# Gate, up and down weights cast to the bfloat16 scratch by DRAM-to-DRAM transfers during the first tile's input products

### Which function is being tuned?

```python
h = rmsnorm(x, g_pre_mix)
z = h @ w_in                                   # 1024 x 2560
u, zq, zf, zi, zg = split(z)                   # 512 columns each
y_pool = pool_mix(u, ...)                      # windowed means, per-group map
o = hgrn_run(S0, q, k, v, logf)                # gated recurrence, 4 heads x 128
y_mix = concat([y_pool, rmsnorm(o) * silu(zg)]) @ w_out
x = x + rmsnorm(y_mix, g_post_mix)
h2 = rmsnorm(x, g_pre_ffn)
f = (silu(h2 @ w_gate) * (h2 @ w_up)) @ w_down # 1024 x 2816, twice, and 2816 x 1024
x = x + rmsnorm(f, g_post_ffn)
```

### What does the change do?

The 11 `wgu` blocks and the 6 `wdn` pieces are cast from the float32 weights straight to the bfloat16 scratch, by DMAs that GpSimd issues: the `wgu` ones one every 7 items from the first tile's gates on, the `wdn` ones one every 9 items from the first gate product of tile 1 on. They stand in seven groups, each with a semaphore. Tiles, the first too, load these blocks only from the scratch (LR on SyncE), and their stores fall away; `win` and `wout` are handled as before. Three small output stores of tile 0 (SO, UO) stand earlier in the list. The semaphores that this needs are won by sharing: those of the output stores, of two kinds of transposing DMAs, and of unused ring slots.

```diff
-        ("UH", 2), ("A", 0, 0), ("OY", 1, 3), ("W", 2, "v", 2), ("W", 2, "g", 2), ("S", 0, 0, 0), ("S", 0, 0, 1),
+        ("UH", 2), ("A", 0, 0), ("OY", 1, 3), ("W", 2, "v", 2), ("W", 2, "g", 2), ("S", 0, 0, 0), ("S", 0, 0, 1), ("UO", 0), ("SO", 0, 0), ("SO", 0, 1),
...
-def stored_at(key):
-    return 2 if key in (("wgu", 1), ("wgu", 3)) else 1
+AHEAD = [[("wgu", 0)], [("wgu", 1)], [("wgu", 2), ("wgu", 3)], [("wgu", 4), ("wgu", 5), ("wgu", 6)],
+         [("wgu", 7), ("wgu", 8), ("wgu", 9), ("wgu", 10)], [("wdn", (0, 0)), ("wdn", (0, 1)), ("wdn", (0, 2))],
+         [("wdn", (1, 0)), ("wdn", (1, 1)), ("wdn", (1, 2))]]
+AHEAD_GROUP = {key: g for g, keys in enumerate(AHEAD) for key in keys}
+
+
+def with_casts(items, first, step, keys):
+    out, at = [], items.index(first)
+    for i, it in enumerate(items):
+        out.append(it)
+        if i >= at and (i - at) % step == 0 and keys:
+            out.append(("PC", keys.pop(0)))
+    return out
...
-        cast = rep <= stored_at(key)
+        cast = rep == 1 and key not in AHEAD_GROUP
         ins.setdefault(free, []).append(("LD" if cast else "LR", n))
-        if rep == stored_at(key):
+        if cast:
             ins.setdefault(max(begin[n] + 1, items.index(("NK", 1, 0))), []).append(("ST", n))
...
-    out = plan_start()
-    out += plan_a(1, NT) + plan_b(1, NT)
+    out = with_casts(plan_start(), ("GB", 1, 0), 7, [key for keys in AHEAD[:5] for key in keys])
+    out += with_casts(plan_a(1, NT), ("G", 1, 0), 9, [key for keys in AHEAD[5:] for key in keys]) + plan_b(1, NT)
...
+            elif k == "PC":
+                h.dma_start(out=scratch(it[1]), in_=source(it[1])).then_inc(ahead[AHEAD_GROUP[it[1]]], 16)
...
-                    h.dma_start(out=y_d[r0:r0 + 128, :], in_=x_of(t, j)).then_inc(st_y[t % 3][j], 16)
+                    q.wait_ge(st_y[j], 16 * (t - 1))
+                    h.dma_start(out=y_d[r0:r0 + 128, :], in_=x_of(t, j)).then_inc(st_y[j], 16)
...
             elif k == "LR":
                 n = it[1]
-                m = kept[blocks[n][0]]
+                key = blocks[n][0]
                 free_home(q, n)
-                q.wait_ge(st_ring[home[m]], 16 * store_no[m])
+                if key in AHEAD_GROUP:
+                    g = AHEAD_GROUP[key]
+                    q.wait_ge(ahead[g], 16 * len(AHEAD[g]))
+                else:
+                    q.wait_ge(st_ring[home[kept[key]]], 16 * store_no[kept[key]])
                 h.dma_start(out=part(n), in_=scratch(blocks[n][0])).then_inc(ld_ring[home[n]], 16)
```

More of the change, by code:

```diff
@@ L654, in build_program, with turned @@
     ld_x = [[sem(f"ld_x{i}_{j}") for j in range(4)] for i in range(3)]
-    st_y = [[sem(f"st_y{i}_{j}") for j in range(4)] for i in range(3)]
-    ld_ring = [sem(f"ld_ring{i}") for i in range(NSLOT)]
+    st_y = [sem(f"st_y{j}") for j in range(4)]
+    ahead = [sem(f"ahead{g}") for g in range(len(AHEAD))]
+    ld_ring = [sem(f"ld_ring{i}") for i in range(NHOME)]
     ld_cast = [sem(f"ld_cast{i}") for i in range(NHOME)]
     st_ring = [sem(f"st_ring{i}") for i in range(NHOME)]
-    n1t_dma = [sem(f"n1t_dma{j}") for j in range(4)]
+    n1t_dma = [sem(f"n1t_dma{j}") for j in range(2)]
     n2t_dma = [sem(f"n2t_dma{j}") for j in range(4)]
-    tl_dma = [sem(f"tl_dma{j}") for j in range(4)]
+    tl_dma = [sem(f"tl_dma{j}") for j in range(2)]
+    def turned(t, j, first):
+        return 16 * (2 * (t - first) + j // 2 + 1)
     nk_dma = sem("nk_dma")
@@ L805, in rows_ready @@
         if dma1(t):
-            q.wait_ge(n1t_dma[j], 16 * (t - 3))
+            q.wait_ge(n1t_dma[j % 2], turned(t, j, 4))
         else:
@@ L1010, in tensor_program @@
                 if dma2(t):
-                    q.wait_ge(tl_dma[j], 16 * (t - 2))
+                    q.wait_ge(tl_dma[j % 2], turned(t, j, 3))
                 else:
@@ L1383, in vector_program @@
                     if dma2(prev[1]):
-                        q.wait_ge(tl_dma[prev[2]], 16 * (prev[1] - 2))
+                        q.wait_ge(tl_dma[prev[2] % 2], turned(prev[1], prev[2], 3))
                     else:
@@ L1652, in sync_program @@
                 h.dma_start_transpose(out=actT_p[:, :, j * 128:(j + 1) * 128], in_=xn[xn_of[("N1C", t, j)]][:, :]).then_inc(
-                    n1t_dma[j], 16)
+                    n1t_dma[j % 2], 16)
             elif k == "N2T" and dma2(it[1]):
@@ L1669, in sync_program @@
                 h.dma_start_transpose(out=yT_p[:, 4:8, j * 128:(j + 1) * 128], in_=yhg_of(t, j)[:, :]).then_inc(
-                    tl_dma[j], 16)
+                    tl_dma[j % 2], 16)
             elif k == "XL":
@@ L1676, in sync_program @@
                     elif t > 3:
-                        q.wait_ge(st_y[t % 3][j], 16 * x_turn(t - 3))
+                        q.wait_ge(st_y[j], 16 * (t - 3))
                     r0 = (t - 1) * TT + j * 128
@@ L1706, in sync_program @@
         q.wait_ge(S["st_ys"], 16)
-        for t in range(max(NT - 2, 1), NT):
-            for j in range(4):
-                q.wait_ge(st_y[t % 3][j], 16 * x_turn(t))
+        for j in range(4):
+            q.wait_ge(st_y[j], 16 * (NT - 1))
+        for g in range(len(AHEAD)):
+            q.wait_ge(ahead[g], 16 * len(AHEAD[g]))
         q.wait_ge(S["st_last"], 128)
```

### What does the profiler show before the change?

One profiled execution on the slowest core, in us unless ns is written; L12 is line 12 of the kernel. 1 busy time (PEld: TensorE's weight loads), 2 busy tenths in 40 slices (PEclk: granted clock), 3 DMA queues, 4 the chain that ended last, 5 costly groups with the idle time before them and its releaser, 6 DMA issues.

```text
span 2820.0 us, 43781 instructions; the slowest of 8 cores (2804.9 to 2820.0 us)
## 1 busy us (share of the span) xinstructions
PE 2721.1 (96%) x13838; PEld 1277.5 (45%) x14112; DVE 1539.3 (55%) x2263; ACT 948.5 (34%) x2273; POOL 697.6 (25%) x1351
## 2 busy tenths in 40 slices
PE   5878998999999999999999999999999999999998
PEld 2434444444444444444444444444444444444443
DVE  5464454646556465555646456564645646564422
ACT  3634322333333333323333332333333333333211
POOL 4431221412223131221313122131312213131100
PEclk8999999999999999999999999999999999999999
DMA  9396698675656757575675767668576756755553
GB/s 192 118 203 148 158 219 232 166 238 170 215 172 199 204 155 238 170 229 167 188 206 167 225 172 228 170 176 218 155 243 163 226 168 183 226 156 197 153 203 117
DMA packets 256283, 531.08 MB, mean 188 GB/s; under 512 B 183983, under 2 KB 186893, under 8 KB 208826
## 3 DMA queue, kind: packets, MB, share of 16 engines
q1 hardware_dynamic: 243162, 469.53, 56.2%
q0 software_dynamic: 12896, 58.72, 8.9%
HBM read 452.86 MB, written 59.34 MB: 182 GB/s over the span
## 4 chain that ended last, share of the span: by engine, by line
PE 90%; DMA 3%; DVE 3%; issue 2%; ACT 1%; POOL 1%; DVEq 0%; SPq 0%; POOLq 0%; ACTq 0%
PE psum L1032 41%; PE psum L1046 21%; PE psum L886 11%; PE psum L1017 8%; PE psum L892 7%; DMA xb<-x 1%; DMA wgu_s<-ring 1%; DVE fb L1314 1%; DMA ring<-w_in 1%; DVE hT L1427 0%; PE psum L974 0%; DMA ring<-w_down 0%; PE psum L962 0%; PE psum L989 0%; DMA actT<-xn 0%
## 5 line engine op out<-in xcount | busy, mean ns | idle before, releaser
L1032 PE MATMUL psum<-actF,ring 128*128 128x512 bf16 x5430 | 1222.9, 380 | 22.9 <-DVE hT L1427 6.3
L1032 PEld LDWEIGHTS psum<-actF,ring 128*128 128x128 bf16 x5568 | 536.1, 98 | 636.1 <-issue 24.2
L1046 PE MATMUL psum<-ring,hT 128*128 128x512 bf16 x2765 | 631.7, 379 | 3.7 <-DVE fb L1443 1.0
L1427 DVE TENSOR_TENSOR hT<-sgate,psum 128x512 bf16<-128x512 bf16 x352 | 241.6, 687 | 653.6 <-PE psum L1032 640.0
L1201 ACT ACTIVATE sgate<-psum 128x512 bf16<-128x512 f32 (+1 forms) x374 | 214.8, 574 | 820.7 <-PE psum L1032 808.9
L1046 PEld LDWEIGHTS psum<-ring,hT 128*128 128x128 bf16 x2816 | 274.8, 98 | 334.0 <-issue 4.8
L1477 POOL TENSOR_SCALAR stat<-stat 128x1 f32<-128x1 f32 (+1 forms) x260 | 71.3, 274 | 1247.0 <-ACT junk L1160 680.5
L886 PE MATMUL psum<-actT,ring 128*128 128x512 bf16 x1504 | 354.6, 382 | 3.9 <-DVE actT L1260 1.5
L886 PEld LDWEIGHTS psum<-actT,ring 128*128 128x128 bf16 x1536 | 150.5, 98 | 184.6 <-issue 7.8
L892 PE MATMUL psum<-ring,actT 128*128 128x512 bf16 x931 | 218.9, 382 | 3.8 <-DMA ring<-w_in 2.1
L1314 DVE RECIPROCAL fb<-tE 128x512 f32<-128x512 f32 (+1 forms) x68 | 216.5, 3184 | 6.4 <-DVE tE L1299 6.2
(11 more groups left out here) (199 smaller groups left out, 2404.5 us busy)
## 6 DMA issues: line engine op xcount, KB each, us to landing
ring<-wgu_s SPq DMA_DIRECT2D x163, 1024.0 KB, 6.5
ring<-win_s SPq DMA_DIRECT2D x70, 1024.0 KB, 6.5
ring<-wdn_s SPq DMA_DIRECT2D x60, 1024.0 KB, 5.8
xb<-x SPq DMA_DIRECT2D x64, 512.0 KB, 10.2
ring<-wout_s SPq DMA_DIRECT2D x30, 1024.0 KB, 5.5
y<-xb POOLq DMA_DIRECT2D x60, 512.0 KB, 10.2
ring<-wdn_s SPq DMA_DIRECT2D x30, 768.0 KB, 4.9
ring<-w_gu POOLq DMA_DIRECT2D x11, 1024.0 KB, 14.6
```

Of the source, the lines that this page charges most:

```text
L1032: ins = h.matmul(bank(it)[:, 0:T], sv[:, 0 if k == "G" else 1, kc, lo:lo + 128], actF_of(t)[:, kc, 0:T], start=(kc == 0), stop=(kc == 7))
L1046: ins = h.matmul(bank(key)[0:P, :], hT_of(t)[:, fc, j * 128:j * 128 + P], sv[:, f, :], start=(fc == 0), stop=(fc == NFC - 1))
L1427: h.tensor_tensor(hT_of(t)[:, fc, 0:T], sgate[g % 2][:, 0:T], bank(it)[:, 0:T], ALU.mult).then_inc(S["u_hm"], 1)
```

### What were the times without the change?

| what | value |
|---|---|
| time, median of 3 runs | 2820.25 us (2819.84 to 2821.99) |
| the profiled execution, its own time | 2821.84 us |
| span of the slowest core in it | 2820.0 us (cores 2804.9 to 2820.0) |
| TensorE (PE) busy | 2721.1 us, 96% |
| VectorE, ScalarE, GpSimd busy | 55%, 34%, 25% |
| chain that ended last | PE 90%, DMA 3%, DVE 3%, issue 2% |
| PE busy in each 170 us from 560 us on (to 1240 us) | 169.1 us |
| PE busy from 0 to 70 us | 40.55 us, DMA share 0.97 |
| `w_gu` casts into buffers | 13, the first issued at 145.9 us |
| `w_down` casts into buffers | 6, issued from 284.5 to 367.6 us |

### What was predicted before the run?

From about 560 us on TensorE was taken to bound the kernel, so only the first 500 us could move. From 2820.3 us, 12 us of gains off and 3 us of cost added gave 2811 us, range 2803 to 2821.

### What happened to the run time?

Run time went up by 2.5%.

| | before | after |
|---|---|---|
| median | 2820.05 us (4 runs, 2816.09 to 2821.99) | 2890.68 us (4 runs, 2889.99 to 2891.38) |
| ratio | | 1.0252, 95% interval 1.0235 to 1.0270: slower |
| span of the slowest core in the profile | 2820.0 us | 2888.2 us |
| first gate product of the start | 161.6 us | 246.5 us |
| first output product of tile 2, of tile 3 | 290.6, 485.0 us | 374.4, 553.1 us |

The last two lines place the change. The start takes 85 us longer up to the gate products; between the output products of tile 2 and of tile 3 there are 178.7 us instead of 194.3, so 15.6 us come back; from there to the end the traces run in parallel (68.2 us apart at tile 3's output products, 68.2 us at the end).

A forecast was written before the change was run, and what follows sets the result against it.

The forecast's parts named there:

- 12 us back near 350 to 465 us: Sum of gains in the first 500 us: 3.7 us down-product wait, 7 us near 400 us, about 1 us of clock.
- 3 us lost in the start: Charge for slower x and first stores beside the casts, and for eleven more GpSimd DMA issues, in the start.
- The second casts and stores of two gate and up blocks near 400 us: Removing them lets tile 4's x load out some 10 us earlier and land faster: 7 us back, about 1 us of clock.
- the wait for the down weights: First down products' wait for a casting load, 13.45 us on the chain, would go; TensorE stood idle 3.7 us of it.
- eleven casts ... about 6 us a block, 67 us in all: DMA engine time added in the start, from the software queue's 182 us of all engines on 31.46 MB.
- most fits: Most of the casts' 67 us fits into free DMA time before the gate products begin near 160 us.
- The free time named: DMA engines have 30 us free from 70 to 120 us, and the next 40 us are as empty.
- GpSimd's issues: Eleven more DMAs of 0.6 us between gate and norm steps of the start; 3 us charged together with slower x and stores.
- the strongest way to a loss: Casts saturate DMA from 60 to 200 us, tile 2's x and gate/up blocks come late; 15 us lost gives 2823 us.

### Why was the prediction wrong?

The prediction forecast 2811 us from 2820: 12 us back near 350 to 465 us, 3 us lost in the start. Measured were 2890.7 us.

**The main cause.** The eleven DRAM-to-DRAM casts of the gate and up weights cost 82 us: with them left out, the block loads fetching other weights of the same size instead, and all else of the change kept, the kernel took 2808.3 us. They put about a hundred microseconds of full DMA engines into the start, and while they are outstanding whatever the next step needs from the hardware queue is late. In the changed kernel that was tile 2's x (70.1 us to landing instead of 20.4), for which TensorE stood 37.8 us; x stood in its queue behind the sample state's load, whose 0.5 KB packets went one by one between the packets of the casts (55.3 us to landing instead of 23.6). Then came the gain vectors (62.7 and 102.1 us instead of 15.3 and 17.5), for which GpSimd stood 40.8 and TensorE 37.0 us.

**The gains were right, and a little small.** The second casts and stores of two gate and up blocks near 400 us and the wait for the down weights were put at 12 us. From tile 2's output products to tile 3's the kernel now takes 178.7 us instead of 194.3: 15.6 us. TensorE is busy for all of the 140 us from 420 to 560 us; before, it stood 7.2 us from 425 to 465 us alone. Every run with the new load path whose two marks were read (casts behind the gain item, in small packets, spaced, behind the small transfers, left out) has the same 178.7 us. That the kernel without the gate and up casts took just 2820.3 - 12 = 2808.3 us is partly luck: its trace has 15.6 us back there and 1.5 us lost ahead of it.

**The step that failed: "eleven casts ... about 6 us a block, 67 us in all", of which "most fits" in free engine time, with 3 us charged.** In place of the 3 us the casts cost 82 us. The step failed in two ways.

First, the size. The 6 us came from a row of the software queue that held casts into on-chip buffers and stores of y. From 80 to 112 us the DRAM-to-DRAM casts moved 3.18 MB in 0.880 x 32 = 28.2 us of all engines, 8.9 us per MB, 9.3 us a block and by that rate an estimated 102 us for eleven; and with the casts moved behind the gain item the engines are full from their issue near 83 us to about 200 us. The free time named was 30 us, and 25 us (0.62 x 40) behind it, 55 us in all.

Second, and this decides where it hurts, sharing the engines was charged as a delay of a few microseconds, as if each transfer kept a share by bytes. The rows show turns by packets while casts are outstanding: 275 against 275 in the changed kernel, and 191 against 190, 117 against 115 and 192 against 192 with the casts at three other places. With cast packets of 1.83 us and packets of 0.04 us beside them the hardware queue kept 2.3% of the time. With casts cut into small packets (1093 against 1100) it kept 81.7% (its own packets were larger there, 3.5 KB against 0.46 KB), and the gains landed in 17.5 and 35.1 us. The Trainium skill, "DMA: Bandwidth & Descriptors", section "Queues, rings and completion order", says that a DMA engine goes round the queues it has work for and takes one whole packet from each; the trace agrees, with the counts above.

**GpSimd's issues** were put at 0.6 us each and that is what they cost in the changed kernel (0.52 to 0.76 us). They become a stall of up to 46.9 us only where casts are cut into many packets.

**The other side.** As the strongest way to a loss the prediction named the right mechanism, x late and DMA engines saturated from 60 to 200 us, and priced it at 15 us; the rows give about 75 us of stalls, 5.5 us more of TensorE waiting for VectorE behind the sample state's store (VectorE stood 11.1 us), and several small shifts. The price was a guess at the delay, not the time to drain what stands in the queue: that was 67 us by the prediction's own figure, and near 100 us as measured.

**No place helps.** Behind the gain loads the casts delayed the state's store (80.7 us to landing; 2885.8 and 2887.2 us in all); behind that store, the block and x loads of the gate stage (2890.5 us); spaced 18 items apart, the first weights' stores and the state's store (2857.6 to 2862.6 us, the best with casts). Shown are the casts as the cause, the turns by packet, and the late transfers. Not settled is how the 82 us divide between the turns and the sheer volume of the casts: both kernels that cut the casts into smaller packets made GpSimd stand in its issues, for 115.5 and 113.1 us, and took 2919.8 us and about 2940 us. Not measured are x and the gains loaded on the casts' own queue, ahead of them, and x issued ahead of the sample state's load; that an area for more descriptors would free GpSimd is not shown either.

### What carries over to other kernels?

Before you move bulk transfers into a stretch whose DMA share looks low, list each transfer that the next steps need from there on, and price each as if it had to wait for the whole backlog; the average share says nothing on that. Look at the microseconds per packet of both queues, not at their bytes; at the number of packets that stand ahead of the needed transfer in its own queue; and at the in-order engines that will stand behind a late load. Take the price of a transfer from rows of the same kind (DRAM to DRAM, or into a buffer), and check in the trace how far apart spaced casts are in time: placed 18 items apart here, six of them were issued within 38 us and formed a backlog. Casts spaced by time were not tried.

### What did the runs show of the hardware?

- As long as both had work, the two DMA queues were served packet for packet: 275 and 275 in 42 us, 191 and 190 in 38 us, 192 and 192 in 45 us, 1093 and 1100 in 18 us. In the first 18 of those 42 us packets of 1.83 us on the one queue left 2.3% of the time to the other, whose packets took 0.04 us.
- With the hardware queue served this slowly, SyncE stood 51.2 us in the issue of one 512 KB load, where it took 0.65 us before.
- A cast from DRAM to DRAM over whole contiguous blocks took 8.9 us of all 16 engines per MB written, where the casts into buffers from 30 to 60 us before took 0.881 x 30 / 4.43 = 6.0 us per MB.
- The same casts in an order that can't be merged gave twelve times as many packets in 250 us (24144 against 1968; most of them, 17792, under 512 bytes), and GpSimd then stood in the issue for 115.5 us in five waits; with pieces twice as long it was 113.1 us, and the casts alone ran at 53 GB/s.
- The granted clock averaged 0.66 and 0.59 of full speed over the two windows with the stalls (70 to 120 and 120 to 160 us), in which TensorE was busy for a quarter of the time; before, with TensorE busy for 41.85 of 50 and 39.68 of 40 us, it was 0.90 and 1.00.
